# Column order of the middle chunks: backwards to forwards

## The diff under test

The row operand and the PSUM output of the middle chunks' matmuls lose the reversal. Weights, order of matmuls and waits are the same, and the first and last chunks, the early chunks and the closing chunks keep their reversed columns.

```diff
                 if not first and not last:
                     for k in range(2):
-                        high, low = backwards(m_hi[:, kt + k, :]), backwards(m_lo[:, kt + k, :])
+                        high, low = m_hi[:, kt + k, :], m_lo[:, kt + k, :]
                         for w, row in ((w_hi, high), (w_lo, high), (w_hi, low)):
                             for m in range(TILES):
-                                mm = pe.matmul(backwards(acc[:, m, 0:T]), w[:, slot, k, m * P:(m + 1) * P], row,
+                                mm = pe.matmul(acc[:, m, 0:T], w[:, slot, k, m * P:(m + 1) * P], row,
                                                start=False, stop=False)
                     mm.then_inc(slots_free, 1)
                     return
```

## The program it belongs to

```python
def decoder_layer(x, ...):
    h = rmsnorm(x, norm_mix)
    parts = jnp.split(h @ w_in, IN_SPLITS, axis=-1)
    ...
    branch_a = (b_gate * conv_y) @ w_conv_out
    ...
    branch_b = att.reshape(n, t, ATT_W) @ w_attn_out
    x = x + (jax.nn.sigmoid(gate_a) * branch_a + jax.nn.sigmoid(gate_b) * branch_b) @ w_out
    h = rmsnorm(x, norm_ffn)
    up, gate = jnp.split(h @ w_ffn_in, 2, axis=-1)
    gate, ffn_state = causal_dwconv(gate, ffn_prev, ffn_conv_w)
    x = x + (jax.nn.silu(gate + ffn_conv_b) * up) @ w_ffn_down
```

## Baseline

| | |
|---|---|
| median of 3 runs | 1504.68 us (1503.13 to 1504.7) |
| the profiled execution's own time | 1503.96 us |
| its span | 1502.3 us |
| TensorE (PE) busy | 1491.9 us, 99% of the span, 12434 matmuls |
| weight loads (PEld) busy | 1489.8 us, 99%, 12434 loads |
| VectorE (DVE), ScalarE (ACT), GpSimd (POOL) busy | 910.9, 745.0, 79.3 us |
| mean granted TensorE clock | 0.998 |

### Profiler output for the unedited kernel

One profiled execution on the slowest core, in us unless ns is written; L12 is line 12 of the kernel. 1 busy time (PEld: TensorE's weight loads), 2 busy tenths in 40 slices (PEclk: granted clock), 3 DMA queues, 4 the chain that ended last, 5 costly groups with the idle time before them and its releaser, 6 DMA issues.

```text
span 1502.3 us, 31560 instructions
## 1 busy us (share of the span) xinstructions
PE 1491.9 (99%) x12434; PEld 1489.8 (99%) x12434; DVE 910.9 (61%) x1157; ACT 745.0 (50%) x756; POOL 79.3 (5%) x145
## 2 busy tenths in 40 slices
PE   9999999999999999999999999999999999999998
PEld 9999999999999999999999999999999999999998
DVE  6748587756666446666666565664444656556454
ACT  7555554444555344455555454454444545445453
POOL 0300001001221000100000000000000000000000
PEclk9999999999999999999999999999999999999999
DMA  8677666556888766555587776775555666565553
GB/s 278 231 240 242 184 206 224 154 167 204 247 253 250 248 179 182 179 183 174 179 259 244 248 231 215 252 248 189 183 183 181 181 183 182 179 187 192 185 182 109
DMA packets 145913, 308.58 MB, mean 205 GB/s; under 512 B 10480, under 2 KB 11120, under 8 KB 145280
## 3 DMA queue, kind: packets, MB, share of 16 engines
q1 hardware_dynamic: 139296, 267.68, 56.6%
q0 software_dynamic: 5920, 38.05, 7.6%
q10 hardware_dynamic: 576, 1.05, 0.2%
HBM read 301.32 MB, written 26.38 MB: 218 GB/s over the span
## 4 chain that ended last, share of the span: by engine, by line
PE 98%; DVE 1%; DMA 0%; ACT 0%; SPq 0%; issue 0%; DVEq 0%
PE acc L1072 71%; PE acc L1084 8%; PE acc L1082 8%; PE acc L1083 8%; PE side L1172 0%; PE side L1193 0%; DMA x_in<-x_fm 0%; PE side L1240 0%; DVE yg L1047 0%; DVE w_split L642 0%; PE side L1183 0%; PE acc L1116 0%; PE acc L1098 0%; PE acc L1100 0%; PE acc L1122 0%; PE acc L1099 0%
## 5 line engine op out<-in xcount | busy, mean ns | idle before, releaser
L401 ACT ACTIVATE w_split<-raw 128x1024 fp32r<-128x1024 f32 x501 | 589.2, 1183 | 653.6 <-PE acc L1072 530.3
L642 DVE TENSOR_TENSOR w_split<-raw,w_split 128x1024 fp32r<-128x1024 f32 x501 | 614.0, 1233 | 481.0 <-ACT w_split L401 475.5
L1072 PE MATMUL acc<-h_rows,w_split 128*128 128x264 f32 x6432 | 786.0, 284 | 0.0
L1072 PEld LDWEIGHTS acc<-h_rows,w_split 128*128 128x128 f32 x6432 | 778.4, 194 | 0.2
L1072 PE MATMUL acc<-f_rows,w_split 128*128 128x264 f32 x1704 | 206.2, 284 | 0.0
L1072 PEld LDWEIGHTS acc<-f_rows,w_split 128*128 128x128 f32 x1704 | 205.5, 194 | 0.0
L1084 PE MATMUL acc<-h_rows,w_split 128*128 128x264 f32 x712 | 203.3, 285 | 0.0
L1083 PE MATMUL acc<-h_rows,w_split 128*128 128x264 f32 x712 | 202.5, 284 | 0.0
L1082 PE MATMUL acc<-h_rows,w_split 128*128 128x264 f32 x712 | 202.4, 284 | 0.0
L1084 PEld LDWEIGHTS acc<-h_rows,w_split 128*128 128x128 f32 x712 | 138.1, 194 | 0.0
L1083 PEld LDWEIGHTS acc<-h_rows,w_split 128*128 128x128 f32 x712 | 137.8, 193 | 0.0
(11 more groups left out here) (219 smaller groups left out, 1038.0 us busy)
## 6 DMA issues: line engine op xcount, KB each, us to landing
raw<-w_in SPq DMA_DIRECT2D x181, 512.0 KB, 3.9
raw<-w_ffn_in SPq DMA_DIRECT2D x176, 512.0 KB, 4.3
raw<-w_ffn_down SPq DMA_DIRECT2D x88, 512.0 KB, 3.7
raw<-w_out SPq DMA_DIRECT2D x32, 512.0 KB, 3.7
s_kv<-cache POOLq DMA_DIRECT2D x16, 1020.0 KB, 8.9
raw<-w_conv_out SPq DMA_DIRECT2D x16, 512.0 KB, 4.9
raw<-w_attn_out SPq DMA_DIRECT2D x8, 512.0 KB, 3.7
s_kv<-cache POOLq DMA_DIRECT2D x8, 508.0 KB, 4.8
```

Of the source, the lines that this page charges most:

```text
L401: act.activation(w_hi[:, s % RING], raw[:, s % RING], ACT.Copy).then_inc(hi_ready, 1)
L642: dve.tensor_tensor(w_lo[:, s % RING], raw[:, s % RING], w_hi[:, s % RING].bitcast(F32), ALU.subtract).then_inc(lo_ready, 1)
L1072: mm = pe.matmul(backwards(acc[:, m, 0:T]), w[:, slot, k, m * P:(m + 1) * P], row, start=False, stop=False)
```

## A guess before measuring

TensorE's gapless matmul stream was taken to bound the kernel. Direction was priced at 8870 x 0 ns, with up to 91 us faster or 6 us slower (1511 us) as alternatives; forecast 1505 us, range 1495 to 1520 us.

## Timing with the edit

Change in run time: +0.98%.

The changed kernel took 1518.11 us (median of four, 1517.21 to 1521.35) against 1504.6 us for the kernel before (also four): a ratio of 1.0098, with a 95% interval of 1.0083 to 1.0113. It is slower by about 13.5 us. That lies inside the stated range, but the likeliest case, no change, did not come.

What follows compares the result with a forecast made beforehand.

Steps and rivals of the forecast that it cites:

- the stated range: Whole kernel: 1495 to 1520 us around the predicted 1505 us.
- the likeliest case, no change: Whole kernel: 1505 us, time within 0.2% of the kernel before, chance 0.44.
- TensorE's stream sets the time: 1000 to 1100 us: 833 matmuls without a gap at clock 1.00; VectorE and ScalarE have slack, 50 and 42 of 100 us.
- 8870 middle matmuls: Middle chunks: 71% of the 1502.3 us span, 1067 us, at 120.3 ns gives about 8870 matmuls, 6432 on normalized rows.
- the dearest path to the slower side: Middle matmuls, read forwards, fall to 121.0 ns: 8870 x 0.7 ns = 6 us, 1511 us; slower by over 0.2%: 0.38.
- a hand-over: Between two middle matmuls with new weights: some 10 ns beyond the columns' 110.0 ns, untouched by direction, 8870 x 0 ns.
- a row is contiguous either way: Middle chunks' row reads: reason to think little of a backward-reading cost, which could save up to 8870 x 10.3 ns = 91 us.
- three 128-column matmuls near the end: 1492.51 to 1492.84 us: forward matmuls start 110 ns apart, so loading weights takes about as long as streaming.
- The way to the slower side: Middle chunks: forward reads meet weight loads and other engines' accesses a little worse, 6 us; slower by over 0.2%: 0.38.
- the edge chunks' 121.0 ns: Two edge chunks, 48 matmuls until 1078.15 us, 121.0 ns each; taken as the middle matmuls' slower price, 0.7 ns more.

## Afterwards

### Why the time rose by 13.5 us, and where the prediction stood

**The main cause.** The middle chunks' matmuls became slower because they read their rows from the first token to the last. Turning this read alone made the kernel slower by 14.1 us (1517.34 against 1503.28 us); turning the PSUM write alone changed nothing (1503.92 us). While TensorE reads the row of one matmul it also reads the weight block of the next, as the trace of before shows in an edge chunk: the load for the matmul at 1039.96 us starts together with the matmul ahead of it.

```profile
1039.84 0.28 PE L1082 MATMUL acc<-f_rows,w_split 128*128 128x264 f32 x1
1039.84 0.19 PEld L1083 LDWEIGHTS acc<-f_rows,w_split 128*128 128x128 f32 x1
1039.96 0.28 PE L1083 MATMUL acc<-f_rows,w_split 128*128 128x264 f32 x1
```

The time from one matmul to the next depends on how far apart the addresses of these two reads lie. With rows read from the last token to the first, one distance in eight is dear (123.2 to 123.4 ns against 120.0), and the kernel's placement keeps nearly all rows of the middle chunks off it. With rows read from the first to the last, nearly every distance is dear: among the rows of t_hi and t_lo, two buffers whose offsets run through steps of 32 bytes, fourteen of fifteen cost 0.8 to 6.7 ns. That the neighbour is the weight block is shown by moving the split weights alone by 96 bytes: the kernel that reads backwards went from 1504.08 to 1521.89 us, as slow as with its rows moved by 96 bytes to the weights' offset (1522.0 us), and in the kernel that reads forwards other matmuls became the dear ones.

**The sum closes.** The rows stand in four groups of buffers. In the kernel with the read alone turned, whose trace has no late transfer, a middle matmul costs 1.5 ns more from start to start on h_rows (6432 of them), 1.4 on f_rows (1704), 2.5 on t_hi and t_lo (576) and 2.9 on ab_hi and ab_lo (192): 9.6 + 2.4 + 1.4 + 0.6 = 14.0 us. The change itself cost 13.5 us between the medians, and its trace shows the same prices on all but h_rows, where the late transfer fell.

**What held.** The prediction said that TensorE's stream sets the time, so that a change in one middle matmul goes straight into the end: the stretch from 1000 to 1100 us, full in both kernels at a granted clock of 1.00, held 825 matmuls instead of 833. It counted 8870 middle matmuls; there are 8904. Its range (1495 to 1520 us) held the time, but by its width: the dearest path to the slower side that it priced came to 1511 us.

**The step that failed.** The prediction saw that a matmul of 264 columns starts every 120.3 ns where the columns alone take 110.0 ns, and put the 10 ns down to a hand-over "which the direction does not touch: 8870 x 0 ns". This term was no zero: turning the read cost 1.6 ns on average over the 8904 middle matmuls (14.0 us), and up to 6.6 ns at single distances in the changed kernel. The reason given, that "a row is contiguous either way", looks at the row alone; it left out that a second read runs beside it. The trace of before had a sign of this: the t_hi and t_lo tiles of one index, whose rows begin at the weights' own offset (128 bytes past a multiple of 256), took 123.2 ns a matmul while all others took 120.0 to 120.2. It doesn't show in the merged rows, only in the starts one by one. The prediction also took three 128-column matmuls near the end as a measure of the weight loads; these are transposes of float32 tiles that were not split, so their 110 ns says nothing sure of the loads in the middle chunks.

**The way to the slower side** was named rightly in kind (reading forwards "meets the weight loads ... a little worse") and sized too small: it took the edge chunks' 121.0 ns as the price, 0.7 ns more, 6 us. The measured price was about twice that. The edge chunks' 121.0 ns was no measure of it: they read backwards too, and what their extra time comes from was not tested.

The Trainium skill, "TensorE: Matmul & The Clock Gate", section "Back-to-back issue gap", says that in a stream of weight loads and matmuls the spacing is set by both, and gives N / 2.4 + 2.5 ns for a matmul by itself. For 264 columns that would be 112.5 ns (an estimate from the page). The traces show 120.0 ns in this stream where the addresses keep clear of each other, and over all runs means by place of 117.3 to 126.7 ns in the middle chunks on f_rows. The Trainium skill, "SBUF — State Buffer", section "SBUF: two separate sides", says that on the engines' side only the port pair that VectorE and GpSimd share causes contention, and that TensorE never waits on anyone. As to other engines the traces agree: with the weights moved, the dear matmuls took 123.6 ns with and without work on ScalarE, VectorE and GpSimd beside them. But TensorE's own two reads cost each other time by their addresses, up to 6.7 ns a matmul; there the measurement decides.

**What stays open.** Why forward reads are dear at nearly every distance is argued, not shown. A weight block takes 8 bytes per column (high and low weights alternate) and spans 1024 bytes; a row spans 1056 bytes, and one of each is read every 120 ns. If both are walked the same way, they keep their distance, and one distance in eight is bad; if they are walked against each other, they pass through the bad distance again and again. This fits in the main if weights are walked backwards, but it doesn't explain why a forward read is free at 384 bytes in t_hi and t_lo. Reading the weights the other way, or high and low weights apart, was not tried.

Nor is the forward price of one matmul settled. With high and low parts swapped in place, the kernel still took 1518.71 us, and a high row 128 bytes past the weight block was dear while one 384 past it was free; the rows of t_hi and t_lo say the same (122.1 and 120.0 ns), so the distance counts modulo 512 or more. But a high part of ab_hi at 384 took 122.7 ns, so the distance alone doesn't give the price. What else has a say, perhaps the rows read just before, is open.

### What to carry to other kernels

In this kernel TensorE runs without a gap and every matmul loads new weights. There the address and the direction of the moving operand (the row) are worth about 1% of the time, and they are priced against the address of the stationary operand (the weight block): after any change of placement or direction, look at the starts of single matmuls, not at busy shares. Look at a buffer whose rows lie at different offsets: the kernel one already has may hold the sweep. Don't average two buffers in one sweep, since here the same distance had different prices in different buffers. A layout that is fast in one direction of reading (here rows 96 bytes from the weights' offset) needn't be so in the other.

### What the runs showed of the hardware that was not expected

- Moving the weights by 96 bytes, with no instruction added or removed, cost the backward kernel 17.8 us (1504.08 to 1521.89 us).
- With rows read backwards the price depends on the distance between row and weight block modulo 256: 123.2 to 123.4 ns at 0, 120.0 ns at the seven other steps of 32 bytes.
- The direction of the PSUM write is free for matmuls that go round four PSUM tiles: 1503.92 against 1503.28 us.
- With rows read forwards, distances of 160 and 320 bytes are the dearest in t_hi and t_lo (126.2 to 126.7 ns) and 384 is free (120.0 ns).
